# A decoder trunk on one core: the table of columns eight columns narrower, the columns of c loaded on their own

## The chip, the core and the metric

The kernel runs on one core of a Trainium2 chip. The metric is the device time of one execution in microseconds (us); three executions before the change took 3333.29, 3336.85 and 3339.74 us, median 3336.85.

## The reference, cut to what matters

All data is float32, with 512 tokens of width D = 1024. A conditioning vector c of 1024 numbers is turned into 112 x 128 modulation numbers, and these shift, scale and gate every sub-layer:

```python
mod = c @ mod_w[layer] + mod_b[layer]              # two layers, 6 * 1024 numbers each
kv_shift, kv_scale = split(c @ kv_mod_w + kv_mod_b) # 2 * 1024 more
h = _rms(x) * (1 + scale) + shift                  # adaln, before every sub-layer
x = x + gate * sublayer(h)
```

The sub-layers are, in this order: gated linear attention, expert retrieval, forgetting attention (with one shared set of keys and values) and expert retrieval again. An expert retrieval (PEER) picks for each token 128 of 16384 experts (8 heads x 16), takes the row of each from a table u, forms its product with h, applies gelu and a softmax weight, and sums the 128 rows of a second table v with these weights:

```python
a = gelu(einsum('td,thkd->thk', xb, u_tab[idx]))
y = einsum('thk,thkd->td', gate * a, v_tab[idx])
```

Each row has 1024 numbers, 4096 bytes. Two layers x 512 tokens x 128 experts x 2 tables x 4096 bytes make 1.07 GB of gathered rows.

## The kernel before, in words

The tokens are handled in two halves of 256, and the plan is: attention and routing of layer 0 for half 0, then half 1, then the same for layer 1. Rows are gathered and used for one routed half while the attention and routing of the next run on the other engines; after the last routing only gathered rows are left. Features lie on the 128 partitions, so that one vector of 1024 numbers is 8 columns of 128.

GpSimd issues 2048 indirect DMAs (L1604), each bringing 128 rows, one per partition, into one of the 12 slots of `ring`. A slot is free again when VectorE has formed the dot products with it (L896, 1024 of them, for u) or when TensorE has added it to `acc` (L351, for v). The order of these steps (`STEPS`) and the points of the other work up to which each engine must have caught up are written out in the program.

SyncE issues everything else from one queue, in a fixed order. At the start: x into `xT`, the constants, c as a row into `htok` (`c_row`), eight tiles of modulation weights into `ring` (`mods(d)`, L753), then `col` (L760), four more such tiles, the small weights, four more, four weight tiles into `wring` (`weights(j)`, L747), the masks, twelve more `mods`, and then weight tiles with modulation tiles between them, each gated by what TensorE or VectorE has used up.

The modulation numbers come in two ways. VectorE forms 76 of the 112 columns from the `ring` tiles (L829), each 128 x 1024 multiplied with `c_row` and summed into one column of `mod`. TensorE forms the other 36 in `mods()` at the end of the first routing (L604 to L615): 36 weight tiles in `wring`, 8 products of 128x128 weights with one column of c each. VectorE copies these 36 to `mod` (L839), adds the biases (L841) and writes `mod1` = 1 + `mod` (L842). It does L841 and L842 in three batches: columns 0 to 15, 16 to 39, and 40 to 111; the last one only after it has seen the bank of `mods()` full. `mod1` is read by ScalarE in L1410 and L1415 as the scale of adaln.

`col` holds in 129 columns of 4 bytes: the 8 columns of c, the 112 biases, and 9 columns of gate biases and norm gains (read in L841, L996, L1095, L1226, L1230, L1256).

On-chip tensors are placed one behind the other in the order of the `sb(...)` lines, each start rounded up to 32 bytes. In bytes of a partition: `wring` starts at 41088 (128 past a multiple of 256), `const` at 57472, `col` at 59744, `levmask` at 60288, `mod` at 64384, `mod1` at 64832, `ring` at 66336 (32 past a multiple of 256), and `spread`, `htok`, `kvmem` and `tmp` likewise start 32 bytes past a multiple of 256.

Of the kernel before, what the change touches and what calls it, by code (L numbers as in the profile page):

```python
# [22 lines left out]
P = 128  # L23
D = 1024
SEQ = 512
DC = D // P
# [18 lines left out]
for _name, _count in (("gla_in", 24), ("gla_out", 8),  # L45
# [5 lines left out]
WR = 4  # L51


COL_C = 0
COL_MODB = COL_C + DC
NMOD = 112
COL_BG = COL_MODB + NMOD
COL_ON = COL_BG + GLA_H
# [25 lines left out]
SEMS = """x_loaded mask_loaded mixed const_loaded col_loaded small_loaded tile_started c_loaded mod_used mods_ready sq_ready ms_ready rms_ready xn_ready h_ready hk_ready gate_abs gate_soft level_gap  # L84
 level_exp ql_ready kl_ready attn_ready last_gap last_exp chunk_exp state_ready sqo_ready mso_ready
 rmso_ready rno_ready silu_done o_ready top_ready top_exp idx_ready dot_ready w_made v_used w_zeroed idxf_ready vidx_ready
 gelu_ready otok_ready h_loaded dots_done fgate_abs fgate_soft cum_ready
 fsq_ready fms_ready frms_ready frn_ready negmax_ready p_ready pn_ready fsig_exp fgated act_chain
 dve_chain out_written""".split()


def build(nc, xt, wt, mt, crow, ut, vt, cols, consts, masks, small, wgate, out):
    ctx = ExitStack()
    with ctx:
        def sb(name, shape, dt=F32):
            return ctx.enter_context(nc.sbuf_tensor(name, shape, dt))
# [4 lines left out]
        const = sb("const", [P, NCONST])  # L101
        col = sb("col", [P, NCOL])
        levmask = sb("levmask", [P, 8, P], U8)
        wsmall = sb("wsmall", [P, 2, DC, 16])
        wg2 = sb("wg2", [RANK, GLA_H * GLA_HK])
        mod = sb("mod", [P, NMOD])
        mod1 = sb("mod1", [P, NMOD])
# [101 lines left out]
        sem = {n: ctx.enter_context(nc.semaphore(n)) for n in SEMS}  # L209
# [7 lines left out]


        c_row = htok[:, 1, 0]
        ident, ones = const[:, K_ID:K_ID + P], const[:, K_ONE:K_ONE + P]  # L220
        negmask = const[:, K_NEG:K_NEG + P]
        zeros = const[:, K_ZERO:K_ZERO + P]
# [67 lines left out]
        def taken(eng, name):  # L290

            keep_up[eng.engine](position[name])
            b, n, _ = fills[name]
            eng.wait_ge(bank_taken[b], n)
# [10 lines left out]
        def open_window(q):  # L305


            window[1] = 0 if q is None else WINDOW_END[min(q, len(GATHER) - 1)]
# [15 lines left out]
        def _(pe):  # L324
# [89 lines left out]
            def bank(name, b):  # L414

                if nfill[b]:
                    pe.wait_ge(bank_taken[b], nfill[b])
                nfill[b] += 1
                fills[name] = (b, nfill[b], None)
                position[name] = begun[0]  # L420
                return banks[b]

            def done(mm, name):
                b, n, _ = fills[name]
                nfull[b] += 1
                fills[name] = (b, n, nfull[b])
                position[name] = begun[0]
                mm.then_inc(bank_full[b], 1)

            def tile(which):  # L430

                j = len(order_of_tiles)
                order_of_tiles.append(which)
                pe.wait_ge(w_ready[j % WR], 16 * (j // WR + 1))
                return wring[:, j % WR], j
# [168 lines left out]

            def mods():

                pe.wait_ge(sem["col_loaded"], 16)
                b = bank("mod_pe", 3)
                for i in range(NMOD - MODS_DVE):
                    w, _ = tile(TILES["mod_pe"] + i)  # L610
                    for c in range(DC):
                        mm = pe.matmul(b[:, i:i + 1], w[:, c], col[:, COL_C + c:COL_C + c + 1], start=c == 0, stop=c == DC - 1)  # L612
                        if c == 0:
                            mm.then_inc(sem["tile_started"], 1)
                done(mm, "mod_pe")  # L615
# [123 lines left out]
        @block.sync  # L739
        def _(sp):  # L740
            keep_up[sp.engine] = lambda x: None
            open_window(None)
            def weights(j):

                if j >= WR:
                    sp.wait_ge(sem["tile_started"], j - WR + 2)
                sp.dma_start(wring[:, j % WR], wt[order_of_tiles[j]]).then_inc(w_ready[j % WR], 16)  # L747

            def mods(d):

                if d >= NSLOT:
                    sp.wait_ge(sem["mod_used"], d - NSLOT + 1)
                sp.dma_start(ring[:, d % NSLOT], mt[d]).then_inc(m_ready[d % NSLOT], 16)  # L753

            sp.dma_start(xT[:], xt.rearrange("(c p) t -> p c t", p=P)).then_inc(sem["x_loaded"], 16)
            sp.dma_start(const[:], consts).then_inc(sem["const_loaded"], 16)
            sp.dma_start(c_row, crow).then_inc(sem["c_loaded"], 16)
            for d in range(8):
                mods(d)
            sp.dma_start(col[:], cols).then_inc(sem["col_loaded"], 16)  # L760
            for d in range(8, NSLOT):
                mods(d)
            sp.dma_start(wsmall[:].rearrange("p a c n -> p (a c n)"), small).then_inc(sem["small_loaded"], 16)
            sp.dma_start(wg2[:], wgate).then_inc(sem["small_loaded"], 16)
            for d in range(NSLOT, 16):
                mods(d)
            for j in range(WR):
                weights(j)
            sp.dma_start(view(tmp, 7168, 8 * P), masks).then_inc(sem["mask_loaded"], 16)
            for d in range(16, 28):  # L770
                mods(d)
            at = max(MODS_AFTER) + 1
            for j in range(WR, at):
                weights(j)
                for d in MODS_AFTER.get(j, ()):
                    mods(d)
            while at < len(order_of_tiles):
                n = 1
                while at + n < len(order_of_tiles) and order_of_tiles[at + n] == order_of_tiles[at] + n:
                    n += 1  # L780
                first = order_of_tiles[at]
                if n < 2 * WR or at % WR:
                    head = n if n < 2 * WR else (-at) % WR
                    for j in range(at, at + head):

                        sp.wait_ge(sem["tile_started"], j - WR + 2)
                        sp.dma_start(wring[:, j % WR], wt[order_of_tiles[j]]).then_inc(w_ready[j % WR], 16)
                    at += head
                    continue
                with sp.Fori(0, n // WR) as i:  # L790
                    for r in range(WR):
                        sp.wait_ge(sem["tile_started"], i * WR + (at + r - WR + 2))
                        sp.dma_start(wring[:, r], wt[bass.ds(i * WR + (first + r), 1)].rearrange("o p c n -> (o p) c n"))\
                            .then_inc(w_ready[r], 16)
                at += n // WR * WR
            for hf in range(NHALF):
                sp.wait_ge(x_ffn[1][hf], DC * TBH)
                sp.dma_start(out.rearrange("(c p) t -> p c t", p=P)[:, :, hf * HALF:(hf + 1) * HALF],
                             xT[:, :, hf * HALF:(hf + 1) * HALF]).then_inc(sem["out_written"], 16)
            sp.wait_ge(sem["out_written"], 32)  # L800
# [5 lines left out]
        def _(dve):  # L806
# [10 lines left out]
            def link(ins):  # L817
                mark(ins)
                settle()
# [13 lines left out]
            def mod_batch(first, count):  # L833
# [3 lines left out]
                if first + count == NMOD:  # L837
                    full(dve, "mod_pe")
                    freed(dve.tensor_copy(mod[:, MODS_DVE:], bank_of("mod_pe")[:, 0:NMOD - MODS_DVE]), "mod_pe")  # L839
                    taken(dve, "mod_pe")  # L840
                link(dve.tensor_tensor(mod[:, at], mod[:, at], col[:, COL_MODB + first:COL_MODB + first + count], ALU.add))  # L841
                dve.tensor_scalar(mod1[:, at], mod[:, at], 1.0, None, ALU.add).then_inc(sem["mods_ready"], 1)  # L842
# [777 lines left out]
def layout(inputs):  # L1620
# [3 lines left out]
    a = {k: np.asarray(v) for k, v in inputs.items()}  # L1624
# [5 lines left out]
    def small(w):  # L1630
        return w.reshape(DC, P, -1).transpose(1, 0, 2)

    def column(v):
        return v.reshape(-1, P).T
# [5 lines left out]
    wt = np.empty((NTILES, P, DC, P), np.float32)  # L1640
# [6 lines left out]
                       ("mod_pe", np.concatenate([tiles(w) for w in (a["mod_w"][0], a["mod_w"][1], a["kv_mod_w"])])[MODS_DVE:])):  # L1647
        wt[TILES[name]:TILES[name] + len(part)] = part
    col = np.zeros((P, NCOL), np.float32)
    col[:, COL_C:COL_C + DC] = column(a["c"][0])  # L1650
    mt = np.concatenate([w.T.reshape(-1, P, D) for w in (a["mod_w"][0], a["mod_w"][1], a["kv_mod_w"])])[:MODS_DVE]
    col[:, COL_MODB:COL_MODB + 96] = column(a["mod_b"].reshape(-1))
    col[:, COL_MODB + 96:COL_MODB + NMOD] = column(a["kv_mod_b"])
    col[:, COL_BG:COL_BG + GLA_H] = column(a["gla_b_gate"][0])
# [5 lines left out]
    wsmall = np.stack([small(gla_in[:, wide:]), small(kvf[:, 2 * D:])], axis=1).reshape(P, -1)  # L1660

    const = np.zeros((P, NCONST), np.float32)
# [5 lines left out]
    mask = np.empty((P, 8, P), np.float32)  # L1668
    for lev, half in enumerate(LEVELS + [0]):
# [5 lines left out]
    const[:, K_PICK4 + GLA_H - 1] = 1  # L1675
    const[:, K_PICK16 + FOX_H - 2] = at < FOX_HD
    const[:, K_PICK16 + FOX_H - 1] = at >= FOX_HD
    return {"xt": a["x"][0].T, "wt": wt, "mt": mt, "crow": np.broadcast_to(a["c"][0], (P, D)), "u": a["peer_u"].reshape(-1, D), "v": a["peer_v"].reshape(-1, D), "cols": col, "consts": const, "masks": mask.reshape(P, -1), "small": wsmall,
            "wgate": a["gla_w_gate2"][0]}


# [16 lines left out]
```

## Time and profile before

| | us |
|---|---|
| median of three executions | 3336.85 |
| the profiled execution, its own time | 3341.89 |
| its span, first to last instruction | 3340.0 |
| TensorE busy, of the span | 2291.4 |
| VectorE busy | 1974.3 |
| GpSimd busy | 1978.6 |
| ScalarE busy | 350.8 |
| TensorE clock granted, mean | 0.833 |

The profile page shows each engine's busy time, then the span in 40 equal slices of 83.5 us: a digit per slice for the busy tenths of an engine, and the rate that the DMA engines moved. A transfer is cut into packets, here one per partition (4096 bytes for a weight tile or a gathered slot), with 16 further packets of 4 bytes that signal its end. All transfers of a core share 16 DMA engines. Where a packet table gives a share, it is the time of the packets over 16 engines times the window; it can come out above 100%, since packets of one engine overlap by some ns.

### The profile page before, as it was taken

The page shows a single profiled execution, that of the slowest core. Times are in us where ns is not written, and L with a number is a line of the kernel's source. Part 1 is how long each engine was busy: PE and PEld are TensorE (multiplying, and loading weights), DVE is VectorE, ACT ScalarE, POOL GpSimd, SP SyncE. Part 2 cuts the span into 40 slices and gives each one's busy share as a digit, 9 for nine tenths or more (in the row PEclk, how much of TensorE's full clock was granted, in tenths as well). Part 3 has the DMA queues.
Part 4 walks back from the last instruction along what each step waited for, and adds up shares of the span by engine and source line. Part 5 has one row for each costly group of instructions (what it writes and reads, how often), then busy time and mean ns, then how long its engine had stood idle before and what let it go on. Part 6 is the DMA issues. An engine that isn't in the chain of part 4 may idle for free. (4 is left out here: it accounts for less than half of the span.)

```text
span 3340.0 us, 30691 instructions
## 1 busy us (share of the span) xinstructions
PE 2291.4 (69%) x10632; PEld 1308.9 (39%) x10632; DVE 1974.3 (59%) x4625; ACT 350.8 (11%) x657; POOL 1978.6 (59%) x2053
## 2 busy tenths in 40 slices
PE   6889907886857787997947787998688500770176
PEld 4869905355711475334711375333453100110011
DVE  7668996228694577118695387317830999009800
ACT  2121002001200211111200211111110000000000
POOL 0001565665577655676567665677666577777675
PEclk8988558997989987897979988797799855995599
DMA  9556998999999999999999999999999889999998
GB/s 391 182 199 217 409 409 334 409 409 345 402 409 393 379 409 406 357 409 394 401 390 391 379 408 403 331 409 405 389 405 409 326 347 410 409 409 409 409 409 352
DMA packets 347315, 1257.73 MB, mean 377 GB/s; under 512 B 38288, under 2 KB 40592, under 8 KB 347168
## 3 DMA queue, kind: packets, MB, share of 16 engines
q0 software_dynamic: 294912, 1073.87, 81.6%
q1 hardware_dynamic: 52256, 181.94, 14.3%
q8 instruction: 86, 1.41, 0.2%
q14 instruction: 61, 0.50, 0.0%
HBM read 1253.57 MB, written 2.10 MB: 376 GB/s over the span
## 5 line engine op out<-in xcount | busy, mean ns | idle before, releaser
L1604 POOL DMA_INDIRECT ring<-in_u,idx x1024 | 974.6, 952 | 937.9 <-DVE dots L896 451.1
L896 DVE CUSTOM_DVE_ANT_0 ring<-ring,h_now 128x1024 f32<-128x1024 f32 x976 | 1157.7, 1218 | 314.0 <-DMA ring<-in_u,idx 296.8
L351 PE MATMUL acc<-ring,spread 128*32 128x512 f32 x4096 | 925.2, 607 | 460.1 <-DMA ring<-in_v,idx_by_k 455.8
L1604 POOL DMA_INDIRECT ring<-in_v,idx_by_k x1024 | 1000.2, 977 | 401.2 <-issue 237.8
L351 PEld LDWEIGHTS acc<-ring,spread 128*32 128x32 f32 x4096 | 216.0, 110 | 1067.8 <-issue 1055.3
L445 PE MATMUL bank<-hT,wring 128*128 128x256 f32 x2048 | 462.0, 386 | 0.8 <-ACT tmp L1422 0.8
L445 PEld LDWEIGHTS bank<-hT,wring 128*128 128x128 f32 x2048 | 393.5, 194 | 72.4 <-issue 18.8
L1268 DVE TENSOR_REDUCE f_nm<-bank 128x1 f32<-128x128 f32 (+3 forms) x64 | 31.3, 490 | 290.1 <-PE bank L687 290.1
L896 DVE CUSTOM_DVE_ANT_0 ring<-ring,htok 128x1024 f32<-128x1024 f32 x48 | 57.1, 1224 | 170.9 <-DMA ring<-in_u,idx 170.1
L1422 ACT ACTIVATE tmp<-bank 128x256 f32<-128x256 f32 (+3 forms) x212 | 92.3, 436 | 568.5 <-PE bank L445 456.3
L445 PE MATMUL bank<-tmp,wring 128*128 128x256 f32 x512 | 117.6, 392 | 23.3 <-DVEq L1296 20.1
L365 PE MATMUL h_now<-const,acts 128*128 128x128 f32 x8 | 3.1, 388 | 186.9 <-DVE acts L903 186.9
L463 PE MATMUL bank<-hT,const 128*128 128x256 f32 x128 | 47.8, 554 | 116.1 <-DVEq L966 62.1
L916 DVE SCALAR_TENSOR_TENSOR xT<-h_now,mod,xT 128x128 f32<-128x128 f32 x64 | 17.2, 343 | 186.5 <-PE h_now L385 186.4
L612 PEld LDWEIGHTS bank<-col,wring 128*128 128x128 f32 x576 | 119.7, 325 | 0.0
L612 PE MATMUL bank<-col,wring 128*128 128x1 f32 x576 | 119.7, 346 | 0.0
L445 PEld LDWEIGHTS bank<-tmp,wring 128*128 128x128 f32 x512 | 99.9, 197 | 40.8 <-DVEq L1296 20.8
L1019 DVE COPY_PREDICATED tmp<-levmask,bank 128x512 f32<-128x512 uint8 x32 | 23.2, 734 | 140.5 <-PE bank L509 140.5
L829 DVE CUSTOM_DVE_ANT_0 ring<-ring,htok 128x1024 f32<-128x1024 f32 x76 | 89.8, 1221 | 26.2 <-DMA ring<-in_mt 25.7
L1105 DVE MAX8 tmp<-tmp 128x8 f32<-128x128 f32 (+1 forms) x184 | 34.0, 258 | 108.0 <-ACT tmp L1422 107.5
L463 PEld LDWEIGHTS bank<-hT,const 128*128 128x128 f32 x128 | 36.6, 294 | 126.5 <-issue 73.8
L896 DVE DVE_READ_ACCUMULATOR2_ANT dots<- 128x1 f32 x1024 | 84.0, 82 | 0.0
(203 smaller groups left out, 2024.8 us busy)
## 6 DMA issues: line engine op xcount, KB each, us to landing
wring<-in_wt SPq DMA_DIRECT2D x260, 512.0 KB, 6.8
ring<-in_mt SPq DMA_DIRECT2D x76, 512.0 KB, 8.0
ring<-in_u,idx POOLq DMA_INDIRECT x1024, 12.1
ring<-in_v,idx_by_k POOLq DMA_INDIRECT x1024, 9.4
xT<-in_xt SPq DMA_DIRECT2D x1, 2048.0 KB, 8.5
out_xt<-xT SPq DMA_DIRECT2D x2, 1024.0 KB, 4.5
htok<-in_crow SPq DMA_DIRECT2D x1, 512.0 KB, 9.5
tmp<-in_masks SPq DMA_DIRECT2D x1, 512.0 KB, 14.9
```

The lines of the kernel that those rows point to most:

```text
L351: mm = pe.matmul(acc[g * QUAD:(g + 1) * QUAD, c], spread[:, g, t * QUAD:(t + 1) * QUAD], ring[:, slot_of(s, i), 512 * c:512 * (c + 1)], st ...
L445: mm = pe.matmul(b[:, 0:HALF], w[:, c], src[:, c], start=c == 0, stop=c == DC - 1)
L463: mm = pe.matmul(b[:, 0:HALF], ones, hT[:, c], start=c == 0, stop=c == DC - 1)
L612: mm = pe.matmul(b[:, i:i + 1], w[:, c], col[:, COL_C + c:COL_C + c + 1], start=c == 0, stop=c == DC - 1)
L829: dve.tensor_tensor_reduce(w, w, c_row, 1.0, 0.0, ALU.mult, ALU.add, mod[:, d:d + 1])\
L896: dve.tensor_tensor_reduce(u, u, h, 1.0, 0.0, ALU.mult, ALU.add, dots[:, b % 2, k:k + 1]).then_inc(sem["dot_ready"], 1)
L916: ins = dve.scalar_tensor_tensor(x, bank_of(name)[:, i * P:(i + 1) * P], mod[:, 48 * l + 40 + c:48 * l + 41 + c], x, ALU.mult, ALU.add)
L1019: freed(dve.copy_predicated(g_attn[:, tb], m, bank_of(name)[:].rearrange("p (a b) -> p a b", a=GLA_H)), name)
L1105: mark(dve.max(values[:, i, 0:8], src[:, i]))
L1268: dve.tensor_reduce(f_nm[:, u % 2:u % 2 + 1], bank_of(name)[:, 0:keys], AX_X, ALU.max, negate=True)\
L1422: freed(act.activation(dst, src(b) if src else b, ACT.Copy, scale=scale), name)
L1604: pool.indirect_dma_start(ring[:, slot_of(s, i)], None, table, bass.IndirectOffsetOnAxis(ap=rows, axis=0))\
```

## The change

`col` loses its first 8 columns and has 121. A new input `ccol`, the 8 columns of c (32 bytes per partition), is loaded by a transfer of its own, right behind that of `col` on SyncE's queue, into the last 8 of the 112 columns of `mod1`. TensorE's `mods()` takes its columns of c from there, and waits for the new semaphore instead of `col_loaded`. VectorE writes those 8 columns of `mod1` in its third batch, behind the bank of `mods()`. Every tensor behind `col` starts 32 bytes lower than before: `levmask`, `mod` and `mod1` at 60256, 64352 and 64800, and `ring` at 66304, which is a multiple of 256, as are the new starts of `spread`, `htok`, `kvmem` and `tmp`. `wring`, `xT`, `hT` and `const` keep their places.

```diff
-COL_C = 0
-COL_MODB = COL_C + DC
+COL_MODB = 0
...
+        c_col = mod1[:, NMOD - DC:NMOD]
...
-                pe.wait_ge(sem["col_loaded"], 16)
+                pe.wait_ge(sem["c_col_loaded"], 16)
...
-                        mm = pe.matmul(b[:, i:i + 1], w[:, c], col[:, COL_C + c:COL_C + c + 1], start=c == 0, stop=c == DC - 1)
+                        mm = pe.matmul(b[:, i:i + 1], w[:, c], c_col[:, c:c + 1], start=c == 0, stop=c == DC - 1)
...
             sp.dma_start(col[:], cols).then_inc(sem["col_loaded"], 16)
+            sp.dma_start(c_col, ccol).then_inc(sem["c_col_loaded"], 16)
...
-    col[:, COL_C:COL_C + DC] = column(a["c"][0])
...
+ "ccol": column(a["c"][0])
```

## Rows read from the trace of the kernel before

**Rows 1.** The page: DMA share and rate in 40 slices of 83.5 us; DMA queues.
```profile
DMA  9556998999999999999999999999999889999998
GB/s 391 182 199 217 409 409 334 409 409 345 402 409 393 379 409 406 357 409 394 401 390 391 379 408 403 331 409 405 389 405 409 326 347 410 409 409 409 409 409 352
...
q0 software_dynamic: 294912, 1073.87, 81.6%
q1 hardware_dynamic: 52256, 181.94, 14.3%
```

**Rows 2.** The page's costliest groups: busy us, mean ns, then idle before and its releaser.
```profile
L896 DVE CUSTOM_DVE_ANT_0 ring<-ring,h_now 128x1024 f32<-128x1024 f32 x976 | 1157.7, 1218 | 314.0 <-DMA ring<-in_u,idx 296.8
L351 PE MATMUL acc<-ring,spread 128*32 128x512 f32 x4096 | 925.2, 607 | 460.1 <-DMA ring<-in_v,idx_by_k 455.8
```

**Rows 3.** DMA packets, window 3000 to 3300 us (queue: packets, MB, share).
```profile
DMA packets 33700, 122.78 MB, mean 409 GB/s; under 512 B 3743, under 2 KB 3743, under 8 KB 33692
q0 software_dynamic: 33692, 122.69, 102.4%
```

**Rows 4.** Timeline, SyncE's queue at the start (start us, duration us).
```profile
7.63 1.08 SPq L760 DMA_DIRECT2D col<-in_cols  x1
8.76 4.51 SPq L753 DMA_DIRECT2D ring<-in_mt  x4
13.31 0.43 SPq L763 DMA_DIRECT2D wsmall<-in_small  x1
```

**Rows 5.** DMA issue of `col`: count, KB, us to landing.
```profile
col<-in_cols SPq DMA_DIRECT2D x1, 64.5 KB, 14.2
```

**Rows 6.** DMA packets, window 20 to 21.6 us, where the packets of `col` run.
```profile
DMA packets 297, 0.63 MB, mean 392 GB/s; under 512 B 32, under 2 KB 160, under 8 KB 297
q1 hardware_dynamic: 297, 0.63, 103.8%
```

**Rows 7.** Timeline, VectorE and ScalarE at the first batch of modulation numbers.
```profile
36.87 0.18 DVE L841 TENSOR_TENSOR mod<-mod,col 128x16 f32<-128x16 f32 x1
...
37.29 3.55 ACT L1415 ACTIVATE hT<-hT,mod 128x256 f32<-128x256 f32 x7 [16.17 <-DVE mod L842]
...
40.40 1.23 DVE L829 CUSTOM_DVE_ANT_0 ring<-ring,htok 128x1024 f32<-128x1024 f32 x1 [3.15 <-DMA ring<-in_mt]
```

**Rows 8.** The instructions that touch `col`: duration min/median/max, first and last start.
```profile
L612 PE MATMUL bank<-col,wring x576: 169/352/353, 297.3 to 416.6; 128*128 128x1 f32 x192
```

**Rows 9.** Timeline around the end of `mods()`.
```profile
427.41 0.20 DVE L839 COPY mod<-bank 128x36 f32<-128x36 f32 x1
```

**Rows 10.** DMA packets, window 31 to 35 us: weight tiles into `wring` alone.
```profile
DMA packets 448, 1.64 MB, mean 410 GB/s; under 512 B 48, under 2 KB 48, under 8 KB 448
q1 hardware_dynamic: 448, 1.64, 102.8%
```

**Rows 11.** DMA packets, window 38 to 52 us: modulation tiles into `ring` alone.
```profile
DMA packets 1574, 5.73 MB, mean 409 GB/s; under 512 B 176, under 2 KB 176, under 8 KB 1574
q1 hardware_dynamic: 1574, 5.73, 102.5%
```

**Rows 12.** DMA rate in 40 slices of 1.5 us, window 160 to 220 us.
```profile
GB/s 0 0 5 0 0 5 0 0 0 0 0 0 0 0 0 0 221 128 0 0 164 388 391 423 415 418 377 404 391 401 418 415 412 415 407 412 410 404 273 14
```

**Rows 13.** Groups by shape: operands at other places; busy us, mean ns.
```profile
L445 PE MATMUL bank<-hT,wring 128*128 128x256 f32 x2048 | 462.0, 386 | 0.8 <-ACT tmp L1422 0.8
L445 PE MATMUL bank<-tmp,wring 128*128 128x256 f32 x512 | 117.6, 392 | 23.3 <-DVEq L1296 20.1 <-DVE xT L871 3.1
L854 DVE TENSOR_TENSOR hT<-xT,rms 128x1024 f32<-128x1024 f32 x16 | 18.9, 1221 | 0.3
L1026 DVE TENSOR_TENSOR tmp<-tmp 128x1024 f32<-128x1024 f32 x14 | 17.1, 1220 | 0.0
```

**Rows 14.** DMA queues, window 350 to 400 us: gathers and weight tiles together.
```profile
q0 software_dynamic: 3466, 12.63, 63.4%
q1 hardware_dynamic: 2125, 7.72, 38.8%
```

More of the change, by code:

```diff
@@ L86, with build @@
  rmso_ready rno_ready silu_done o_ready top_ready top_exp idx_ready dot_ready w_made v_used w_zeroed idxf_ready vidx_ready
- gelu_ready otok_ready h_loaded dots_done fgate_abs fgate_soft cum_ready
+ gelu_ready otok_ready h_loaded dots_done c_col_loaded fgate_abs fgate_soft cum_ready
  fsq_ready fms_ready frms_ready frn_ready negmax_ready p_ready pn_ready fsig_exp fgated act_chain
  dve_chain out_written""".split()
-def build(nc, xt, wt, mt, crow, ut, vt, cols, consts, masks, small, wgate, out):
+def build(nc, xt, wt, mt, crow, ut, vt, cols, ccol, consts, masks, small, wgate, out):
     ctx = ExitStack()
@@ L1677, in layout @@
     const[:, K_PICK16 + FOX_H - 1] = at >= FOX_HD
-    return {"xt": a["x"][0].T, "wt": wt, "mt": mt, "crow": np.broadcast_to(a["c"][0], (P, D)), "u": a["peer_u"].reshape(-1, D), "v": a["peer_v"].reshape(-1, D), "cols": col, "consts": const, "masks": mask.reshape(P, -1), "small": wsmall,
+    return {"xt": a["x"][0].T, "wt": wt, "mt": mt, "crow": np.broadcast_to(a["c"][0], (P, D)), "u": a["peer_u"].reshape(-1, D), "v": a["peer_v"].reshape(-1, D), "cols": col, "ccol": column(a["c"][0]), "consts": const, "masks": mask.reshape(P, -1), "small": wsmall,
             "wgate": a["gla_w_gate2"][0]}
```

## The prediction, made before the change was run

> **What bounds the kernel now.** I read the page's slices first. [rows 1] shows the DMA engines at nine tenths or more in 33 of the 40 slices, and 22 slices move 400 GB/s or more: 22 x 83.5 = 1837 us in which the 16 engines have no time left. The reader is to see that the number hardly varies: 409 is reached again and again and never passed. Next the queues: the gathers alone take 81.6% of the engines' time, the plain transfers 14.3% [rows 1]. Then the costliest groups, for who waits: VectorE sits idle 296.8 us before its dot products until a row of u lands, and TensorE 455.8 us before its sums until a row of v lands [rows 2]. Compute engines are late in places (the slices at 326 to 357 GB/s), but most of the stretch from the first gather to the end goes at the pace of the transfers. In the last of it, 3000 to 3300 us, nothing but gathers runs: 33692 packets take 102.4% of 16 x 300 us, which is 4915 us; 29949 of them are rows of 4096 bytes, so a row costs 164.1 ns of one engine, its share of the end packets included [rows 3]. So the questions are: does the change alter the bytes or the packets, does it alter the price of a packet, and does it move the start.
>
> **The start: the added transfer.** `col` goes from 516 to 484 bytes per partition, and 128 packets of 32 bytes come behind it. What does a small packet cost? Between 20 and 21.6 us the table shows 297 packets with 103.8% of 16 x 1.6 = 25.6 us, so 26.6 us [rows 6]. 32 of them are end packets, 128 (160 less the 32) are those of `col`, and 137 are of 4096 bytes. The 137 take 137 x 0.164 = 22.5 us; 4.1 us are left for 128 packets, 32 ns each. A line through 516 bytes at 32 ns and 4096 bytes at 164 ns gives 13 ns + 0.037 ns per byte, so 14 ns for 32 bytes. Each engine has 8 such packets: 8 x 14 = 0.11 us, and with its end packet about 0.12 us. From above, if a 32-byte packet costs as much as one of `col`: 8 x 32 ns = 0.26 us. From below: zero, were it hidden in the gaps of other transfers. The 32 bytes less per row of `col` give back 8 x 1.2 = 0.01 us. I take 0.12 us.
>
> It is on the path at the start: six modulation tiles follow the first batch, and VectorE waits 3.15 us for the first of them until it lands [rows 7]; what goes into the queue ahead of them delays them by its own time. ScalarE's first scaling waits for L842 [rows 7], but VectorE's ten tiles ahead of L841 ran without a wait, so that point doesn't move. `col` itself lands at 7.6 + 14.2 = 21.8 us [rows 4, 5] and is read first at 36.87 us [rows 7]: 15 us of cover.
>
> SyncE's queue gets one more issue. An issue there takes from 0.43 us to 4.51 / 4 = 1.13 us [rows 4]. Queued behind it are four modulation tiles, the small weights and all the rest. They are issued up to 1.13 us later, but `col`, issued just ahead of them, lands 14.2 us after its issue, though its packets take 0.26 us: it stands in line for over 12 us behind what is issued already [rows 5]. That line covers the later issue; without it the cost would be at most 1.13 us. GpSimd's queue isn't passed by anything.
>
> **The columns of c in `mod1`.** TensorE's 36 x 8 products are the same, with one moving column [rows 8]. The wait changes its semaphore: the new one is up at about 22 us, the products start at 297.3 us, so it holds nothing, and queued behind it is nothing that could be late. How fast TensorE reads a column from `mod1` instead of `col` no row shows. Nearest: the same product with moving data in `hT` or in `tmp`, 386 and 392 ns, 1.6% apart, at clocks that differ too [rows 13]. On the stretch of 119.3 us that would be 1.9 us either way. It is covered: the last product starts at 416.6 us, and VectorE takes the bank at 427.41 us [rows 8, 9] out of its own order of work, so TensorE may be 10 us later before VectorE waits. Cost 0. VectorE's third batch writes the 8 columns where it wrote them before, behind the full bank; no wait is added to it.
>
> **The addresses.** Everything behind `col` starts 32 bytes lower. VectorE's and ScalarE's operations on `mod`, `mod1`, `levmask`, `rms`: the same operation on 128x1024 takes 1221 ns on `hT` and `xT` (multiples of 64) and 1220 ns on `tmp` (32 past one) [rows 13]. Cost 0; bounds from the same two rows, 1 ns in 1220, under 0.1%, on engines that the transfers mostly hold up: 1 us either way.
>
> The transfers are the part that weighs, since 0.3% of a packet's price is already 6 us. All gathered rows now land at multiples of 256 bytes instead of 32 past one. Before, `wring` lay 128 past such a multiple and `ring` 32 past. Weight tiles alone: 1.028 x 64 us over 400 packets, 164.5 ns [rows 10]. Modulation tiles into `ring` alone: 1.025 x 224 us over 1398 packets, 164.2 ns [rows 11]. Gathers into `ring`: 164.1 ns [rows 3]. Side by side, packets of both sizes counted: 63.4% of 800 us over 3466 is 146.3 ns for gathers, 38.8% of it over 2125 is 146.1 ns for weights [rows 14]. So a start 64-byte aligned or not makes less than 0.3% of difference, and the pace of 409 GB/s looks like a limit of what all share. A start that is a multiple of 256 is in no row. I take 0, the value to which all four lie nearest; the ends are kept for the rivals.
>
> The skill page "DMA: Bandwidth & Descriptors", section "How a descriptor splits into AXI transactions", says that a descriptor off a 256-byte boundary also pays for the bytes between that boundary and its start. By it 4096 bytes would cost 129 beats in `ring` before, 128 after, and 132 in `wring` (the Trainium skill, same section, applied here to the writing side, which is my own step). Against it: `wring` ought then to be 2.3% dearer than `ring`, and [rows 10, 11] have 0.2%.
>
> **The sum.** Profiled execution 3341.89 us (span 3340.0 and 1.9 around it) + 0.12 + 0 + 0 = 3342.0. The median of the runs shown is 5.0 us lower, so on their scale 3336.85 + 0.12 = 3337.0 us. What a measurement of this kernel can tell from no change is about 0.2%, 6.7 us: the three runs themselves lie 6.5 us apart.
>
> **Rivals.**
>
> *Aligned gathers are cheaper.* Mechanism: a row that starts at a multiple of 256 in `ring` needs no part of a further access. For it: the rate is pinned at 409 GB/s wherever the engines are full, yet single slices of 1.5 us reach 418 to 423 [rows 12], so 409 is no hard ceiling. Against it: [rows 10, 11, 14]. Price if it is 32 bytes in 4096, 0.78%: over the 1837 us of full slices 14 us, over all 3030 us of gathers 24 us; 19 in the middle, 3318 us. If it is the step from 409 to 423, 3.3% of 1837 us: 61 us, 3276 us. Chance 0.17 in all, 0.10 of it for the small one.
>
> The page's rule above is the small form of this rival; by it alone the time would be that 3318 us.
>
> *Aligned starts collide.* On the other side: `ring`, `spread`, `htok`, `kvmem` and `tmp` now all start at multiples of 256, and the 16 engines write rows of 4096 bytes into slots that start there, while VectorE and TensorE read from the same memory. If that lengthens a gathered packet, all of the full stretches grow. Place: the gathers, [rows 3]. For it only that no row shows such a start; against it, that the pace was blind to the two starts seen. It decides from 6.7 / 1837 = 0.36%, 0.6 ns of a packet. At 1%, 1.6 ns, it gives +18 us, 3355 us. Chance 0.13.
>
> *The later start is amplified or swallowed.* The first stretch moves by 0 to 0.26 us, and the merged order of gathers and weight tiles afterwards falls a little differently. VectorE and TensorE have their orders written out, so this stays at single us: 3335 to 3339 us, inside of "same", but for 0.03 that it falls out at the fast end.
>
> *The change does nothing of what it says.* The columns of c are needed once, 275 us after they land; nothing hangs on this half of the change, and its absence would be the forecast itself.
>
> **How the numbers follow.** Forecast 0.67; aligned gathers cheaper 0.17; aligned starts collide 0.13; another order at the fast end 0.03. So faster by over 0.2% 0.20, within it 0.67, slower 0.13. The likeliest's own range is 3331 to 3343 us. The range to hold eight in ten takes in the small form of the first rival, except its far end, and the collision up to 0.7%: 3312 to 3350 us; left out are the step to 423 GB/s (0.07), the far end of the small form and the dearer collisions.
>
> **What would show it.** In the profile after: `ccol` as a transfer of 4 KB behind `col`, TensorE's products at L612's place with 352 ns again and VectorE's copy of the bank without a wait: the moved columns right. The wait before the first of the six tiles at about 3.3 us: the start right. The packets in the last 300 us: 33700 at 102.4% and 409 GB/s shows that the address does nothing; 33960 or more packets there (0.8%) and 412 GB/s, the first rival; 33360 or fewer, the second. The prediction is wrong if the slices that stand at 409 stand elsewhere, or if they stay at 409 and the time still moves by over 6.7 us, in which case a compute engine's stretch changed that I cost at nothing.

## The result: 3283.78 us, and the profile after

The changed kernel takes 3283.78 us, median of three executions (3282.82 to 3287.23), against 3336.85 us before. The ratio is 0.9841 with a 95% interval from 0.9824 to 0.9859: 53 us, 1.6% faster. It lies outside the stated range, and the forecast held likeliest was no change.

The page of the changed kernel shows where to look: DMA share and rate in 40 slices, now of 82 us, and the two queues.

```profile
DMA  9556999999999999999999999899999889999998
GB/s 397 186 199 217 419 420 344 419 419 351 413 416 392 385 419 414 363 419 399 416 386 398 384 418 410 334 419 397 388 409 419 338 341 420 420 420 420 420 419 363
...
q0 software_dynamic: 294912, 1073.87, 81.5%
q1 hardware_dynamic: 52400, 181.94, 14.4%
```

Against [rows 1] the queues carry the same packets and bytes (144 packets more in q1: the 128 of c and 16 end packets), and the share of the engines' time is the same. But of the 15 slices that stood at 409 or 410 GB/s, 14 stand at 419 or 420 (one at 416). The engines are as full as before and move some 2.5% more per microsecond. The waits follow the transfers (groups of the same page: busy, mean, idle before and its releaser):

```profile
L898 DVE CUSTOM_DVE_ANT_0 ring<-ring,h_now 128x1024 f32<-128x1024 f32 x976 | 1154.3, 1218 | 283.9 <-DMA ring<-in_u,idx 277.8
...
L352 PE MATMUL acc<-ring,spread 128*32 128x512 f32 x4096 | 916.0, 605 | 437.4 <-DMA ring<-in_v,idx_by_k 433.0
```

The dot product still takes 1218 ns and the sum 605 instead of 607 ns; VectorE waits 19 us less and TensorE 23 us less for rows than in [rows 2]. What is done with the rows is hardly faster; the rows come sooner. TensorE's clock isn't the cause: the mean granted clock was 0.837 in the profiled execution here and 0.833 in that of before, but over all executions of this document it ran from 0.832 to 0.837 where `ring` starts at a multiple of 256 and from 0.831 to 0.838 where it doesn't.

The price of a packet, worked out as in the prediction. Packets of the changed kernel, window 2950 to 3250 us, where only gathers run:

```profile
DMA packets 34559, 125.90 MB, mean 420 GB/s; under 512 B 3842, under 2 KB 3842, under 8 KB 34551
...
q0 software_dynamic: 34551, 125.80, 102.5%
```

1.025 x 4800 us over 34551 - 3842 = 30709 rows is 160.2 ns a row, against 164.1 ns in [rows 3]. It is the start of the row in `ring` or something that comes with it; the experiments separate the two.

### The profile page after: what moved, and what is told of

It reads as the page before. It is cut to its first block and busy times, and to the rows that moved or that the text cites. A ratio compares the mean times of both kernels' runs of the same rounds, so it can differ in the third digit from the quotient of the medians.

```text
span 3282.0 us, 30692 instructions
## 1 busy us (share of the span) xinstructions
PE 2269.3 (69%) x10632; PEld 1299.5 (40%) x10632; DVE 1969.6 (60%) x4625; ACT 350.7 (11%) x657; POOL 1972.0 (60%) x2053
## 3 DMA queue, kind: packets, MB, share of 16 engines
q1 hardware_dynamic: 52400, 181.94, 14.4%
## 5 line engine op out<-in xcount | busy, mean ns | idle before, releaser
L898 DVE CUSTOM_DVE_ANT_0 ring<-ring,h_now 128x1024 f32<-128x1024 f32 x976 | 1154.3, 1218 | 283.9 <-DMA ring<-in_u,idx 277.8
L352 PE MATMUL acc<-ring,spread 128*32 128x512 f32 x4096 | 916.0, 605 | 437.4 <-DMA ring<-in_v,idx_by_k 433.0
L613 PEld LDWEIGHTS bank<-mod,wring 128*128 128x128 f32 x576 | 119.7, 325 | 0.0
L613 PE MATMUL bank<-mod,wring 128*128 128x1 f32 x576 | 119.6, 346 | 0.0
L446 PEld LDWEIGHTS bank<-tmp,wring 128*128 128x128 f32 x512 | 99.9, 197 | 39.9 <-DVEq L1298 20.9
## 6 DMA issues: line engine op xcount, KB each, us to landing
tmp<-in_masks SPq DMA_DIRECT2D x1, 512.0 KB, 14.4
```

The lines of the kernel that those rows point to most:

```text
L352: mm = pe.matmul(acc[g * QUAD:(g + 1) * QUAD, c], spread[:, g, t * QUAD:(t + 1) * QUAD], ring[:, slot_of(s, i), 512 * c:512 * (c + 1)], st ...
L446: mm = pe.matmul(b[:, 0:HALF], w[:, c], src[:, c], start=c == 0, stop=c == DC - 1)
L613: mm = pe.matmul(b[:, i:i + 1], w[:, c], c_col[:, c:c + 1], start=c == 0, stop=c == DC - 1)
L898: dve.tensor_tensor_reduce(u, u, h, 1.0, 0.0, ALU.mult, ALU.add, dots[:, b % 2, k:k + 1]).then_inc(sem["dot_ready"], 1)
```

## The experiments

Each of these kernels is the kernel before or the changed one with unused bytes placed between on-chip tensors, or with one tensor moved; no transfer, instruction or order is altered beyond that. "Rate" is that of the window 2950 to 3250 us. Ratios are to the kernel before on the same chip: 3337.77 us for the first four runs, 3337.10 for the next four, 3336.61 for the last four.

| kernel | `ring` past a multiple of 256 | the tensors behind `ring` | us | ratio (95% interval) | rate |
|---|---|---|---|---|---|
| before | 32 | 32 | 3337.77 | 1 | 409 |
| pad_all | 64 | 64 | 3335.50 | 0.9992 (0.9982 to 1.0001) | 409 |
| after_unaligned | 32 | 32 | 3336.95 | 0.9996 (0.9986 to 1.0005) | 409 |
| ring_only | 64 | 32 past a multiple of 64 | 3337.65 | 0.9999 (0.9989 to 1.0009) | 409 |
| rest_only | 32 | 64 | 3337.29 | 0.9998 (0.9988 to 1.0007) | 409 |
| at128 | 128 | 128 | 3337.79 | 1.0005 (0.9996 to 1.0015) | 409 |
| at256 | 0 | 0 | 3291.14 | 0.9866 (0.9849 to 0.9882) | 420 |
| ring256_only | 0 | 32 | 3289.33 | 0.9860 (0.9843 to 0.9876) | 420 |
| rest256_only | 32 | 0 | 3337.29 | 1.0002 (0.9992 to 1.0011) | 409 |
| move_qn8 | 0 | 0 | 3290.33 | 0.9861 (0.9844 to 0.9877) | 420 |
| after_66560 | 0 | 0 | 3292.46 | 0.9862 (0.9845 to 0.9878) | 420 |
| all256 | 0 | 0 | 3290.20 | 0.9861 (0.9844 to 0.9877) | 420 |
| after_again | 0 | 0 | 3288.35 | 0.9852 (0.9835 to 0.9868) | 420 |

### Is it the place on the chip or the changed inputs?

**pad_all**: the kernel before with 32 bytes more ahead of `ring`.

```diff
+        pad0 = sb("pad0", [P, 8])
         ring = sb("ring", [P, NSLOT, D])
```

> The kernel before with one unused tensor of 32 bytes ahead of ring, nothing else: ring, spread, htok, kvmem and tmp start at a multiple of 64 (ring at 66368, 64 past a multiple of 256); transfers and inputs are those of before. Theory 1 (the on-chip start decides, and 64 bytes is the step that counts): about 3284 us, 420 GB/s in the last 300 us, as the changed kernel. Theory 1b (the step is 256 bytes): 3337 us, 409 GB/s. Theory 2 (the added input moves where the inputs lie in HBM): 3337 us, 409 GB/s.

Measured: 3335.50 us and 409 GB/s, no change. A multiple of 64 is not enough. Theories 1b and 2 both survive this run.

**after_unaligned**: the changed kernel with the same line, which puts `ring` and all behind it back to their old addresses.

```diff
+        pad0 = sb("pad0", [P, 8])
         ring = sb("ring", [P, NSLOT, D])
```

> The changed kernel with one unused tensor of 32 bytes ahead of ring, so that ring and all behind it lie where they lay before (66336, 32 past a multiple of 64), while col, the transfer of c and the small tensors are those of the change. Theories 1 and 1b: back at 3337 us and 409 GB/s. Theory 2 (place of the inputs in HBM, or the smaller col): stays at 3284 us and 420 GB/s.

Measured: 3336.95 us and 409 GB/s, the time of before. The whole gain is gone, although the added input, the narrower `col`, the transfer of c and the lower places of `levmask`, `mod` and `mod1` are all still in. Its packets in the same window:

```profile
DMA packets 33706, 122.79 MB, mean 409 GB/s; under 512 B 3748, under 2 KB 3748, under 8 KB 33698
...
q0 software_dynamic: 33698, 122.69, 102.4%
```

4915 us over 29950 rows: 164.1 ns, as in [rows 3]. So theory 2 falls, and the start-up part of the change costs or gives nothing that can be measured (0.9996 of before).

**ring_only** and **rest_only**: `ring` alone, or all but `ring`, at a multiple of 64.

```diff
+        pad0 = sb("pad0", [P, 8])
         ring = sb("ring", [P, NSLOT, D])
+        pad1 = sb("pad1", [P, 8])
```

> The kernel before with 32 unused bytes ahead of ring and 32 behind it: ring alone starts at a multiple of 64, spread, htok, kvmem and tmp stay 32 past one. If the start of what the transfers write counts: 3284 us, 420 GB/s. If it is what the engines read and write beside the transfers (spread, htok, kvmem, tmp): 3337 us.

```diff
         ring = sb("ring", [P, NSLOT, D])
+        pad1 = sb("pad1", [P, 8])
```

> The kernel before with 32 unused bytes behind ring: ring stays 32 past a multiple of 64, spread, htok, kvmem and tmp start at a multiple of 64. If the start of what the transfers write counts: 3337 us and 409 GB/s. If the engines' own operands count: 3284 us.

Measured: 3337.65 and 3337.29 us. With the step at 64 these two tell nothing apart, since pad_all, which moves both, does nothing either; they had to be repeated at 256.

### Which step, and which tensor?

**at128** and **at256**: 96 and 224 bytes ahead of `ring`.

```diff
+        pad0 = sb("pad0", [P, 24])    # at128; [P, 56] in at256
         ring = sb("ring", [P, NSLOT, D])
```

> The kernel before with 96 unused bytes ahead of ring: ring, spread, htok, kvmem and tmp start 128 past a multiple of 256, as wring does. If a multiple of 128 is enough: 3284 us, 420 GB/s in the last 300 us. If it takes a multiple of 256: 3337 us, 409 GB/s.

> The kernel before with 224 unused bytes ahead of ring: ring (66560) and all behind it start at a multiple of 256, another one than in the changed kernel, with col, its transfer and the small tensors as before. If the multiple of 256 is the whole of the gain: 3284 us, 420 GB/s. If the gain hangs on the changed transfers or on the one address 66304: 3337 us.

Measured: 3337.79 us at 128, 3291.14 us at 256. The starts 32, 64 and 128 past a multiple of 256 all cost the same, and the multiple itself is 1.3% faster. No other offset was run.

**ring256_only** and **rest256_only**: the pair of above, now at 256.

```diff
+        pad0 = sb("pad0", [P, 56])
         ring = sb("ring", [P, NSLOT, D])
+        pad1 = sb("pad1", [P, 8])
```

> The kernel before with 224 unused bytes ahead of ring and 32 behind it: ring alone starts at a multiple of 256, spread, htok, kvmem and tmp stay 32 past one. If the start of the gathered rows is the cause: 3284 us, 420 GB/s. If it is the start of the operands of the engines: 3337 us, 409 GB/s.

```diff
         ring = sb("ring", [P, NSLOT, D])
+        pad1 = sb("pad1", [P, 56])
```

> The kernel before with 224 unused bytes behind ring: ring stays 32 past a multiple of 256, spread, htok, kvmem and tmp start at one. If the start of the gathered rows is the cause: 3337 us, 409 GB/s. If it is the start of the operands of the engines: 3284 us.

Measured: 3289.33 us with `ring` alone, 3337.29 us with all the others. Window 2950 to 3250 us of ring256_only, then of rest256_only:

```profile
DMA packets 34555, 125.90 MB, mean 420 GB/s; under 512 B 3838, under 2 KB 3838, under 8 KB 34547
```

```profile
DMA packets 33697, 122.78 MB, mean 409 GB/s; under 512 B 3741, under 2 KB 3741, under 8 KB 33689
```

This is the verdict on the cause: 30709 rows of 4096 bytes in 300 us where `ring` starts at a multiple of 256, 29948 where it doesn't. What the engines read and write besides (`spread`, `htok`, `kvmem`, `tmp`) plays no part. These runs move `ring` for the engines that read it too, but the last table of this document separates the two: the masks, written into `tmp` at the start, take 162.6 ns a packet in ring256_only, where `tmp` is off the boundary and VectorE's tiles in `ring` are on it, and 159.9 ns in rest256_only, where it is the other way round. The price follows the place that the transfer writes.

### Is there more than the start of `ring`?

at256 stood at 3291 us and the changed kernel at 3284. The last four runs, all on one chip, ask whether these 7 us are something.

**move_qn8**: the kernel before, one line moved. `qn8` has 4 bytes; without it `ring` starts at 66304, just as in the changed kernel.

```diff
-        qn8 = sb("qn8", [P, 1])
         ring = sb("ring", [P, NSLOT, D])
...
         tmp = sb("tmp", [P, 9216])
+        qn8 = sb("qn8", [P, 1])
```

> The kernel before with one line moved: the 4-byte tensor qn8 is placed behind tmp instead of ahead of ring. ring and all behind it then start at 66304 and so on, the very addresses of the changed kernel; col with the columns of c, its transfer and the small tensors ahead are those of before. If the addresses are the whole gain: 3284 us, the same as after_again. If the rest of the change (smaller col, c on its own, the small tensors 32 bytes lower) gives some 6 us of it: 3290 us.

**after_66560**: the changed kernel, `ring` 256 bytes higher.

```diff
+        pad0 = sb("pad0", [P, 64])
         ring = sb("ring", [P, NSLOT, D])
```

> The changed kernel with 256 unused bytes ahead of ring: ring at 66560, a multiple of 512, instead of 66304, which is 256 past one. If the 6 us between at256 and the changed kernel come from the multiple: 3290 us. If they come from the rest of the change: 3284 us, as after_again.

**all256**: the changed kernel with `xT`, `hT`, `wring` and `const` at multiples of 256 as well.

```diff
+        pad0 = sb("pad0", [P, 32])
         xT = sb("xT", [P, DC, SEQ])
...
+        pad1 = sb("pad1", [P, 32])
         ring = sb("ring", [P, NSLOT, D])
```

> The changed kernel with 128 unused bytes ahead of xT and 128 ahead of ring: xT, hT, wring and const start at multiples of 256 too, as do ring and all behind it. If a weight tile still pays for its start 128 past a multiple: 14% of the transfers get cheaper by up to 2.4%, at most 11 us, so 3273 to 3280 us. If it is only the gathered rows that set the pace: 3284 us, as after_again.

**after_again**: no edit.

> The changed kernel itself, on the same chip as the three others, as their yardstick: 3284 us, 420 GB/s in the last 300 us.

Measured: 3290.33, 3292.46, 3290.20 and 3288.35 us, with ratios of 0.9861, 0.9862, 0.9861 and 0.9852, each inside of the others' intervals. The changed kernel itself gave 3288 us here, so most of the 7 us lies between measurements of one kernel, and what is left (2 us against move_qn8) can't be told from nothing. Three readings follow. Moving one tensor of 4 bytes gives the gain of the change, as near as these runs can tell. It makes no difference whether the multiple of 256 is also one of 512. And the weight tiles, about three quarters of the bytes behind the 14.4% of q1, gain nothing measurable from a start at 256: my 3273 to 3280 us for all256 was a miss. No run here is faster than the changed kernel.

## Why the prediction was wrong, point by point

**What bounds the kernel: right.** The transfers set the pace. With the rate in the full slices up by some 2.5% the time fell by 1.3 to 1.6%. The terms fit: 1837 us of full slices x (1 - 409/420) = 48 us; the runs with `ring` at 256 are 44 to 53 us below the kernel before on their chip.

**The start: right in its price, blind to the address.** VectorE's first batch and the wait behind it in the changed kernel (timeline, start and duration in us):

```profile
36.47 0.18 DVE L843 TENSOR_TENSOR mod<-mod,col 128x16 f32<-128x16 f32 x1
...
39.39 1.23 DVE L831 CUSTOM_DVE_ANT_0 ring<-ring,htok 128x1024 f32<-128x1024 f32 x1 [2.54 <-DMA ring<-in_mt]
```

The wait is 2.54 us, not the 3.3 I named as the sign, and the first batch, which I had said doesn't move, comes at 36.47 us instead of 36.87. Both come with the start of `ring`: in after_unaligned, which has the added transfer and the old start, the batch is at 36.88 us and the wait is the one forecast:

```profile
40.53 1.23 DVE L832 CUSTOM_DVE_ANT_0 ring<-ring,htok 128x1024 f32<-128x1024 f32 x1 [3.26 <-DMA ring<-in_mt]
```

The small packets can be priced from the window 20 to 21.6 us of the changed kernel:

```profile
DMA packets 442, 0.62 MB, mean 390 GB/s; under 512 B 306, under 2 KB 306, under 8 KB 442
...
q1 hardware_dynamic: 442, 0.62, 104.2%
```

1.042 x 25.6 = 26.7 us, less 136 large ones at 160.2 ns, leaves 4.9 us for 256 small packets, 19 ns each; I had (32 + 14) / 2 = 23 for the two kinds. The trace also records the duration of every packet by itself: 27 ns for one of `col`, 9 ns for one of the columns of c. SyncE's issue took 1.13 us, the upper end of my bounds, and was covered:

```profile
8.71 1.13 SPq L762 DMA_DIRECT2D mod<-in_ccol  x1
```

after_unaligned, which has all of this without the new start of `ring`, measures it whole: 0.9996, between 0.9986 and 1.0005.

**The columns of c in `mod1`: right.** The products with c in the changed kernel (min/median/max, first and last start), and VectorE's copy of the bank:

```profile
L613 PE MATMUL bank<-mod,wring x576: 169/352/353, 293.4 to 412.7; 128*128 128x1 f32 x192
```

```profile
422.58 0.20 DVE L841 COPY mod<-bank 128x36 f32<-128x36 f32 x1
```

352 ns as in [rows 8], the same stretch of 119.3 us, and VectorE comes to the bank 9.9 us after the last product starts (10.8 before), without a wait, as in [rows 9].

**The addresses: the step that failed.** I took 0 "the value to which all four lie nearest". The four rows had starts at 32 and at 128 past a multiple of 256, and they agreed to 0.2%. From this I concluded that the start doesn't matter. What they showed was only that two misaligned starts (off a multiple of 256) cost the same; at128 confirms that, and pad_all adds a third. The case at hand, a multiple of 256, was in none of them, as I wrote myself, and it is the one that differs. The cost of a row went from 164.1 to 160.2 ns, 2.4%, where I had 0. Two readings beside it were loose, though neither changes this: one slice of [rows 1] is at 410, above the 409 "never passed", and the window of [rows 10] isn't all weight tiles, since the last packets into `ring` end at 31.79 us.

**The first rival: right in its place, wrong in its chance, and near in its large form by luck.** It named the multiple of 256 in `ring`, had 0.17, and its small form (0.78%, 3318 us) was put ahead of the large one (3276 us). The runs lie at 3284 to 3292 us, near the large form. That its size came from the peaks of 418 to 423 GB/s in [rows 12] is luck. In slices of 1.5 us the count of packets scatters around the pace, and the changed kernel's peaks in the same window pass its own 420 too, at up to 431:

```profile
GB/s 0 0 5 0 5 0 0 0 0 0 0 0 0 0 0 46 287 16 57 339 388 399 363 377 363 399 393 404 431 412 418 429 410 429 418 418 412 68 25 0
```

What I had held against it, that `wring` at 128 isn't dearer than `ring` at 32, speaks against a price that grows with the bytes off the boundary, not against one that is the same wherever off it a row starts.

This is also how the rule of the page "DMA: Bandwidth & Descriptors" (the Trainium skill, section "How a descriptor splits into AXI transactions") fares. Its boundary of 256 bytes is the one that the runs show. The estimate that I drew from its count, by carrying it over to the writing side, doesn't hold: 129 beats against 128 would give 0.8% where 2.4% was measured, and 132 beats at 128 past the boundary would be dearer than 129 at 32 past, where at128 gives the ratio 1.0005.

**The second rival: wrong.** No start at a multiple of 256 made anything slower: rest256_only is at 1.0002.

**The chances: wrong.** 0.67 on no change rested on the four agreeing rows alone. A quantity with one untested value, on a resource that is full for 1837 us, left more room than that. The trace before held a better hint than the peaks: of the rows that start from 2950 to 3250 us, 21% took 159 ns by their own records and nearly all others 160 to 172, mean 163.0; in the changed kernel 99.9% took 159.

## What to carry to other kernels

Where transfers are the bound, look at where the buffers they write start: a multiple of 256 bytes per partition is free to arrange (one small tensor moved was enough) and was worth 1.3 to 1.6% here. Two settings that cost the same don't show that a quantity is without effect; they may be on the same side of a step, so ask which value the change brings that no row has. And an edit that only resizes a table can act through everything that lies behind it: undo that part alone (here 32 unused bytes) before crediting the rest.

## What the runs showed of the hardware that I had not expected

The price is the same at 32, 64 and 128 bytes past a multiple of 256 (409 GB/s), and gone at the multiple (420).

The misaligned row does not pay at once or by itself. `wring` stayed 128 past a multiple of 256 in the changed kernel; still the weight tiles into it run faster at first. Window 31 to 35 us, the changed kernel, to be held against [rows 10]:

```profile
DMA packets 466, 1.68 MB, mean 421 GB/s; under 512 B 55, under 2 KB 55, under 8 KB 466
...
q1 hardware_dynamic: 466, 1.68, 102.9%
```

1.029 x 64 us over 411 packets of 4096 bytes is 160.2 ns, where it was 164.5 ns before; the tiles ahead of them in the queue, into `ring`, were aligned now. The same window of all256, where `wring` is aligned too, has hardly less (1.035 x 64 us over 414 packets, 160.0 ns):

```profile
DMA packets 462, 1.70 MB, mean 424 GB/s; under 512 B 48, under 2 KB 48, under 8 KB 462
...
q1 hardware_dynamic: 462, 1.70, 103.5%
```

Most of the fourth weight tile lies behind that window, and it does pay. Mean ns of the 128 packets of each tile, in order of start, from the packets' own records and so without the share of the end packets; in brackets how far the destination lies past a multiple of 256:

| run | last tile into `ring` | 1st to 4th into `wring` | masks into `tmp` |
|---|---|---|---|
| before | 162.9 (32) | 163.7, 163.2, 163.1, 163.1 (128) | 162.6 (32) |
| rest256_only | 162.9 (32) | 163.6, 163.2, 163.1, 163.2 (128) | 159.9 (0) |
| ring256_only | 159.0 (0) | 159.0, 159.0, 159.5, 162.7 (128) | 162.6 (32) |
| after | 159.0 (0) | 159.0, 159.0, 159.0, 161.5 (128) | 159.7 (0) |
| after_again | 159.0 (0) | 159.0, 159.0, 160.0, 163.0 (128) | 159.9 (0) |
| all256 | 159.0 (0) | 159.0, 159.0, 159.0, 159.0 (0) | 159.0 (0) |

So a run of misaligned tiles is free for two or three tiles, then pays up to the full 4 ns a packet, and one aligned tile brings the price most of the way down. Mixed with aligned gathers, misaligned weight tiles don't come to pay. Window 350 to 400 us of the changed kernel, against [rows 14]:

```profile
q0 software_dynamic: 3644, 13.26, 65.0%
q1 hardware_dynamic: 2097, 7.61, 37.3%
```

Counting packets of both sizes, that is 142.7 ns for gathers and 142.3 for weights, where it was 146.3 and 146.1. all256 has 142.8 and 143.5 in the same window, in keeping with all256 gaining nothing. What holds a misaligned row up, and what lets the first tiles of a run escape it, stays open; no run here has a long stretch of misaligned tiles alone behind aligned ones.
